# Beginning the output projection of a hybrid decoder step inside the last group's scan

### What is the reference?

```python
def trunk(x, p, pos, conv_states, ssm_states, make_attend, W):
    ...
            u = rms_norm(h, W['norm_w'][i])
            out, c_new, s_new = mamba_mixer(u, ...)
    ...
            out = attn_mixer(u, pos, attend, W['a_in_w'][j], ...)
        h = h + out
        h = ple_add(h, p[i], W['ple_w'][i], W['ple_gate_w'][i], W['ple_norm_w'][i])

def mamba_mixer(u, ...):
    proj = u @ in_w                      # z, x, B, C, dt
    ...                                  # causal conv, silu, chunked scan (ssd)
    y = y + xh * d_skip[:, None]
    y = y.reshape(b, L, D_INNER) * jax.nn.silu(z)
    yg = y.reshape(b, L, SSM_GROUPS, D_INNER // SSM_GROUPS)
    yg = yg * lax.rsqrt(jnp.mean(yg * yg, axis=-1, keepdims=True) + EPS)
    y = yg.reshape(b, L, D_INNER) * norm_w
    return y @ out_w, new_conv, h        # out_w: 2048 x 1024

def ple_add(h, p_i, ple_w_i, gate_w_i, ple_norm_i):
    gate = jax.nn.sigmoid(rms_norm(h, ple_norm_i) @ gate_w_i)
    return h + gate * (p_i @ ple_w_i)
```

### Which lines change?

Block 0 is loaded at unit 0 of the last group, into the room of the column weights and the raw columns; the late gates (`zlate`) that were kept there get room of their own. Its high and low parts are made a quarter at a time in units 3, 4, 5 and 6 of the last group, and those of block 1 whole in unit 7. The blocks 1, 2 and 3 are placed in the slots that 0, 1 and 2 had. Pieces 0 and 1 are now the first halves of tiles 0 and 1; they wait for y of groups 0 and 1 alone. In the last group the turn of y comes behind the closing of a unit, and the first half of piece 0 is multiplied between units 7 and 8. Block 5 (GATE0 + 1) now follows block 2 in its slot, and is loaded after the last piece, behind `pT0` and `plew0`. ScalarE's and VectorE's places for the parts of block 5 stay as they were.

```diff
+        zlate = placed("zlate", sb.at, [P, 3, GW])
...
-        slot_of = [SLOTS[b % 4] if b < KV0 else SLOTS[(b - KV0 + 2) % 3] for b in range(BLOCKS)]
-
-        before = [-1] * 4 + [0, 1, 2, 4, 5] + [b - 3 for b in range(KV0 + 3, BLOCKS)]
+        slot_of = [SLOTS[(b - 1) % 4 if b < GATE0 else b % 4] if b < KV0 else SLOTS[(b - KV0 + 2) % 3] for b in range(BLOCKS)]
+
+        before = [-1] * 4 + [1, 2, 3, 4, 5] + [b - 3 for b in range(KV0 + 3, BLOCKS)]
...
-        PIECES = [(t, x) for t in range(NY - 2) for x in range(2)] + [(t, x) for x in range(2) for t in (NY - 2, NY - 1)]
+        pair_of = lambda t: [(t, 0), (t + 1, 0), (t, 1), (t + 1, 1)]
+        PIECES = pair_of(0) + [(t, x) for t in (2, 3) for x in range(2)] + pair_of(NY - 2)
...
         def first_pieces(sp):
             sp.wait_ge(q["x_full"], NG * NU)
-            stored_y(sp, NY * (NG - 1) + 1)
+            stored_y(sp, 2 * NY - 1)
             load_piece(sp, 0)
             load_piece(sp, 1)
...
-            for b in (GATE0, GATE0 + 1):
-                load_block(b)
+            load_block(GATE0)
             sp.wait_ge(q["piece_done"], 2 * NY)
             sp.dma_start(pT0[:, :, :], a["pT0"]).then_inc(q["ple_landed"], 16)
             sp.dma_start(plew0[:, :, :], a["plew"][0]).then_inc(q["ple_landed"], 16)
+            load_block(GATE0 + 1)
             load_block(KV0)
...
+        def out_half(pe, n, j):
+
+            t, x = PIECES[n]
+            r = YR[t]
+            pe.wait_ge(q["piece_low"], n + 1)
+            if t >= 2:
+                pe.wait_ge(q["out_added"], t - 1)
+            return three_passes(pe, bank[0:r, 2 * (t % 2) + j, :], yh[:, n % 2, :, 0:r], yl[:, n % 2, :, 0:r], 2 * x + j, x == 0, x == 1)
...
             for n, (t, x) in enumerate(PIECES):
...
                 for j in range(2):
-                    if n == 0 and j == 1:
+                    if n == 0 and j == 0:
+                        continue
+                    if n == 1 and j == 0:
+                        turn_y(NG * NY - 2)
+                        pe.wait_ge(q["xt_ready"], NG * NU)
+                    if n == 1 and j == 1:
                         turn_y(NG * NY - 1)
-                    last = three_passes(pe, bank[0:r, 2 * (t % 2) + j, :], yh[:, n % 2, :, 0:r], yl[:, n % 2, :, 0:r], 2 * x + j, x == 0, x == 1)
+                        pe.wait_ge(q["yT_ready"], NG * NY)
+                    last = out_half(pe, n, j)
...
+                    if g == NG - 1 and u == 0:
+                        sp.wait_ge(q["item_full"], column_items(NG * CF - 1))
+                        sp.wait_ge(q["conv_done"], NG * CF)
+                        load_block(0)
                     if g == NG - 1 and u == 7:
                         first_pieces(sp)
                         load_block(2)
+                        load_block(3)
...
                     if g == NG - 1 and u == NY:
                         sp.wait_ge(q["item_full"], len(ITEMS))
-                        for b in range(2):
-                            load_block(b)
+                        load_block(1)
...
+                    if g == NG - 1 and u == 7:
+                        piece_high(act, 0)
                     if u > SPARSE + 1:
                         take_y(g * NY + tile_of(u) - 2)
...
-                    if n == NG * NU - 1:
-
-                        piece_high(act, 0)
-                        block_high(act, 0)
+                    if g == NG - 1 and SPARSE <= u < SPARSE + PARTS:
+                        block_high(act, 0, [u - SPARSE])
+                    if g == NG - 1 and u == 7:
+                        block_high(act, 1)
...
                         add_state(n)
+                        if u == 7:
+                            piece_low(dve, 0)
...
                     if u >= SPARSE:
                         gate_rows(n)
+                    if g == NG - 1 and SPARSE <= u < SPARSE + PARTS:
+                        block_low(dve, 0, [u - SPARSE])
+                    if g == NG - 1 and u == 7:
+                        block_low(dve, 1)
...
-                    if u > SPARSE + 1:
+                    if u > SPARSE + 1 and g < NG - 1:
                         turn_y(g * NY + tile_of(u) - 2)
                     close_unit(n0 + u)
+                    if u > SPARSE + 1 and g == NG - 1:
+                        turn_y(g * NY + tile_of(u) - 2)
+                    if u == NU - 2 and g == NG - 1:
+                        pe.wait_ge(q["item_taken"], len(ITEMS))
+                        out_half(pe, 0, 0)
                     if u + 2 < NU:
                         open_unit(n0 + u + 2)
```

More of the change, by code:

```diff
@@ L277, in trunk_kernel @@
         acT = placed("acT", XDT0, [P, TW])
-        zlate = placed("zlate", WX0 + 6 * 4 * KT * P, [P, 3, GW])
         sq = placed("sq", S1, [P, 3, TOK])
@@ L592, in first_pieces, with first_row @@
             sp.wait_ge(q["x_full"], NG * NU)
-            stored_y(sp, NY * (NG - 1) + 1)
+            stored_y(sp, 2 * NY - 1)
             load_piece(sp, 0)
             load_piece(sp, 1)
-        def first_inputs(sp, load_block):
+        def first_row(sp):
             sp.wait_ge(q["skip_ready"], NG * NY)
@@ L600, in first_inputs @@
             sp.wait_ge(q["gated"], NG * NY)
-            load_block(3)
             load_row(sp, 0)
@@ L616, in rest_sync @@
             sp.dma_start(plew0[:, :, :], a["plew"][0]).then_inc(q["ple_landed"], 16)
+            load_block(GATE0 + 1)
             load_block(KV0)
-            used(sp, 3)
+            used(sp, 0)
             for j, n in enumerate(("k_norm_w", "a_q_norm_w")):
@@ L808, in turn @@
             last.then_inc(q["turn_full"], 1)
+        def out_half(pe, n, j):
[5 more added lines that the diff above has]
+            return three_passes(pe, bank[0:r, 2 * (t % 2) + j, :], yh[:, n % 2, :, 0:r], yl[:, n % 2, :, 0:r], 2 * x + j, x == 0, x == 1)
         def rest_tensor(pe, turn_y):
-            turn_y(NG * NY - 2)
-            pe.wait_ge(q["item_taken"], len(ITEMS))
             pe.wait_ge(q["btok_ready"], NG * NU)
-            pe.wait_ge(q["xt_ready"], NG * NU)
             pe.wait_ge(q["cbm_ready"], NG * NU)
             for n, (t, x) in enumerate(PIECES):
[L818 to L823, removed]
-                for j in range(2):
-                    if n == 0 and j == 1:
+                for j in range(2):
+                    if n == 0 and j == 0:
[4 more added lines that the diff above has]
+                    if n == 1 and j == 1:
                         turn_y(NG * NY - 1)
-                    last = three_passes(pe, bank[0:r, 2 * (t % 2) + j, :], yh[:, n % 2, :, 0:r], yl[:, n % 2, :, 0:r], 2 * x + j, x == 0, x == 1)
+                        pe.wait_ge(q["yT_ready"], NG * NY)
+                    last = out_half(pe, n, j)
                 last.then_inc(q["piece_done"], 1)
@@ L1019, in rest_scalar @@
             for n in range(2 * NY):
-                if n:
+                if n > 1:
                     piece_high(act, n)
@@ L1460, in _ @@
             store_y(NG * NY - 2)
-            first_inputs(sp, load_block)
+            first_row(sp)
             store_y(NG * NY - 1)
@@ L1733, in _ @@
                     take_y(g * NY + NY - 2)
-                    block_high(act, 1)
+                    piece_high(act, 1)
                     take_y(g * NY + NY - 1)
@@ L1976, in _ @@
                         gate_rows(n)
+                    if g == NG - 1 and SPARSE <= u < SPARSE + PARTS:
+                        block_low(dve, 0, [u - SPARSE])
+                    if g == NG - 1 and u == 7:
+                        block_low(dve, 1)
                     if g < NG - 1 and u == 7:
                         convolve((g + 1) * CF)
-            piece_low(dve, 0)
-            block_low(dve, 0)
+            piece_low(dve, 1)
             mean_y(NG * NY - 1)
             norm_y(NG * NY - 1)
-            block_low(dve, 1)
             rest_vector(dve, chain)
```

### What does the profiler show before the change?

One profiled execution on the slowest core, in us unless ns is written; L12 is line 12 of the kernel. 1 busy time (PEld: TensorE's weight loads), 2 busy tenths in 40 slices (PEclk: granted clock), 3 DMA queues, 4 the chain that ended last, 5 costly groups with the idle time before them and its releaser, 6 DMA issues.

```text
span 1186.0 us, 16092 instructions; the slowest of 8 cores (1176.0 to 1186.0 us)
## 1 busy us (share of the span) xinstructions
PE 1132.1 (95%) x6098; PEld 911.2 (77%) x6098; DVE 718.4 (61%) x1144; ACT 554.1 (47%) x1166; POOL 245.9 (21%) x216
## 2 busy tenths in 40 slices
PE   7999999999999999999995999999999999989988
PEld 7889878897788977899673788886777666659754
DVE  6387357973579836797486612152455689957623
ACT  6244465344653456633664511151344567755422
POOL 0100256102551035500474000000002134300000
PEclk7999999999999999999996999999999999989999
DMA  8112131531215113160219622270332354560210
GB/s 251 49 54 66 31 72 47 142 78 32 71 48 156 63 35 71 46 161 5 66 45 260 176 68 75 86 254 8 121 103 103 117 196 160 200 248 12 70 71 19
DMA packets 63630, 116.67 MB, mean 98 GB/s; under 512 B 25562, under 2 KB 47522, under 8 KB 59458
## 3 DMA queue, kind: packets, MB, share of 16 engines
q1 hardware_dynamic: 63554, 115.65, 32.4%
HBM read 102.27 MB, written 13.36 MB: 98 GB/s over the span
## 4 chain that ended last, share of the span: by engine, by line
PE 47%; DVE 5%; issue 3%; ACT 2%; POOL 2%; DMA 1%; DVEq 0%; ACTq 0%; POOLq 0%
PE bank L560 12%; PE bank L561 11%; PE bank L562 11%; PE bank L849 2%; PE bank L961 2%; PE bank L807 1%; PE bank L946 1%; DVE y L1897 1%; DVE xbc L1836 1%; POOL mix L1499 1%; PE bank L2072 1%; ACT mix L1665 1%; PE bank L2074 1%; PE bank L2073 1%; PE bank L869 1%
## 5 line engine op out<-in xcount | busy, mean ns | idle before, releaser
L2072 PE MATMUL bank<-uH,wxh 128*128 128x344 f32 x536 | 178.3, 333 | 9.5 <-DVE wxl L1744 7.4
L2073 PE MATMUL bank<-uL,wxh 128*128 128x344 f32 x536 | 173.5, 324 | 0.0
L2074 PE MATMUL bank<-uH,wxl 128*128 128x344 f32 x536 | 173.5, 324 | 0.0
L1499 POOL TENSOR_TENSOR mix<-mix,cbm 128x1024 f32<-128x1024 f32 (+2 forms) x36 | 64.9, 1802 | 324.8 <-ACT mix L1665 324.7
L2072 PEld LDWEIGHTS bank<-uH,wxh 128*128 128x128 f32 x536 | 102.9, 192 | 13.9 <-issue 9.3
L2073 PEld LDWEIGHTS bank<-uL,wxh 128*128 128x128 f32 x536 | 102.8, 192 | 0.8 <-issue 0.7
L2074 PEld LDWEIGHTS bank<-uH,wxl 128*128 128x128 f32 x536 | 102.7, 192 | 0.0
L1836 DVE SCALAR_TENSOR_TENSOR xbc<-raw,cw,xbc 128x1035 f32<-128x1035 f32 x72 | 93.5, 1298 | 2.5
L551 DVE SCALAR_TENSOR_TENSOR wl<-wr,gk,wh 128x512 fp32r<-128x512 f32 x120 | 81.1, 746 | 10.7 <-ACT wh L540 10.3
L560 PE MATMUL bank<-wh,uqH 128*40 128x512 f32 (+1 forms) x200 | 80.5, 403 | 1.2 <-DVE uqL L508 1.2
L540 ACT ACTIVATE wh<-wr,gk 128x512 fp32r<-128x512 f32 x120 | 75.6, 713 | 8.3 <-DMA wr<-in_wblk 8.1
(11 more groups left out here) (308 smaller groups left out, 2585.8 us busy)
## 6 DMA issues: line engine op xcount, KB each, us to landing
wr<-in_wblk SPq DMA_DIRECT2D x21, 2048.0 KB, 10.5
wx<-in_win SPq DMA_DIRECT2D x24, 512.0 KB, 5.4
mix<-scratch_acum SPq DMA_DIRECT2D x20, 512.0 KB, 4.6
wz<-in_wz SPq DMA_DIRECT2D x4, 2048.0 KB, 12.2
scratch_yT<-yT SPq DMA_DIRECT2D x20, 256.0 KB, 4.9
yin<-scratch_yT SPq DMA_DIRECT2D x10, 512.0 KB, 4.5
h<-in_xr SPq DMA_DIRECT2D x5, 512.0 KB, 5.4
scratch_h<-h SPq DMA_DIRECT2D x5, 512.0 KB
```

Of the source, the lines that this page charges most:

```text
L1499: pool.tensor_tensor(mv, mv, over(cbm[0:r, n % 2, 0:w], r, HG, w), ALU.mult).then_inc(q["m_ready"], 1)
L2072: pe.matmul(to, wxh[:, n % 3, k, :], high, start=(k == 0), stop=False)
L2073: pe.matmul(to, wxh[:, n % 3, k, :], low, start=False, stop=False)
L2074: last = pe.matmul(to, wxl[:, n % 3, k, :], high, start=False, stop=(k == KT - 1))
```

### How long did it take before?

| | |
|---|---|
| TensorE matmul busy | 1132.1 us, 95% |
| VectorE, ScalarE, GpSimd busy | 718.4, 554.1, 245.9 us |
| three_passes with y (L560, L561, L562), 192 matmuls each | 76.3, 75.8, 75.5 us busy |
| DMA | 116.67 MB, mean 98 GB/s |
| span of a load of a 2048 KB block, median from issue to landing | 10.5 us |

### What happened to the run time?

Run time went up by 2.4%.

The changed kernel took 1221.84 us (median of 4 runs, 1220.09 to 1225.17) against 1193.86 us for the kernel before, run beside it (median of 4, 1187.88 to 1201.25): a ratio of 1.024, 95% interval [1.018, 1.0299]. It is about 28 us slower, where the prediction had 1203 us and 1211 us as its upper bound.

What follows compares the result with a forecast made beforehand. TensorE, almost without a gap from about 650 to past 780 us, was taken to carry any gain or loss to the end: 12.7 us lost less 8 gained, about 4 us slower, 1203 us; range 1191 to 1211.

Steps and rivals of the forecast that it cites:

- The gate's late block costs 12.7 us: Gate projection's start: second block lands near 802 us, delaying the third product 10.2 us, plus about 2.5 us at lower clock.
- The seam gains 8 us (5 to 12): Between last scan and output projection: turns behind closings and an early first half fill part of 13.65 us of waits.
- a split by 638 us: At the seam: the output projection's first piece, taken at 643.71 us before, was estimated to be split by 638 us.
- The quarters of block 0 go mostly into VectorE's waits: Last group's scan: the quarters add 1.15 us to VectorE in each of four units, mostly into its waits.
- The 1.15 us for a quarter: Last group's scan: time each quarter of block 0 was said to add to VectorE, in four units.
- The first piece queues behind a block of weights: At the seam: the first piece still queues behind a 2048 KB block issued near 624 us; before, behind two.
- The way that the prediction named to end not slower: At the seam: first piece lands by 632 us and the clock holds, gaining 14 us, for 1197 us.
- The sum: Whole kernel: 12.7 us lost at the gate less 8 gained at the seam, about 4 us slower, 1203 us.

Runs made afterwards that it cites:

- the first variants: The first four follow-up kernels, measured in one series; the kernel before had a median of 1204.03 us beside them.

### Why was the prediction wrong?

The main cause of the slowdown is one mistake at two places: ScalarE and VectorE work in program order, and stand at something that is not there yet, ahead of work that TensorE needs. The larger part is the second weight block of the gate. It is loaded only after the output projection's last piece, and both engines wait for it ahead of the last tiles' work. The stretch from the first to the third gate product took 15.4 us before and 25.8 to 30.5 us (median 28.4) after; with nothing moved but the split of that block, behind the third sigmoid, it was 15.4 us again on all eight cores, and the kernel took 1.0069 of the time of the kernel before [1.0004, 1.0133], instead of 1.024. The other part is the seam between the last scan and the output projection. There the stretch from the start of the last group's scan to the first gate product went from 224.0 to 234.7 us, and with four places in the programs moved there, and nothing else, it was 225.8 us.

**The gate's late block costs 12.7 us: right that it costs and through which block; the size came out partly by luck.** Measured 10.4 to 15.1 us, median 13.0. Of this TensorE's wait is 9.2 to 14.0 us, where 10.2 us were counted, and the rest, with its lower clock, 1.1 us, where 2.5 us were counted. From issue to the start of the split the block took 10.8 to 15.5 us, against 13.9 us read from the block that had that place before. The working adds the block's landing at 802 us, 5.02, 4.2 and 1.3 us to 813.4 us; they make 812.5 us, and no row stands for the other 0.9 us. One detail missed: TensorE stops one step earlier than foretold, at the last turn of h, because VectorE adds the last tile's output only behind the low parts of the late block. The chain runs through VectorE, and not only through ScalarE and its sigmoid.

**The seam gains 8 us (5 to 12): wrong, and this is the step that failed.** On the cores without a granted clock of 0.81 it lost 10.7 us in place of gaining. The estimate followed the first piece and stopped there. On core 1, whose last group starts at 564.0 us, a split by 638 us is 74 us behind that start; on the cores without 0.81 the first half of the projection began 77.1 to 80.4 us behind it, 3 to 6 us later than meant. The larger omission is that the estimate did not walk the engines' programs on to the next pieces. Piece 1 was split behind the copy of a turn that TensorE had just made: 3.3 us of waiting. The last turn of y now stood between the halves of piece 1, the splits of blocks 2 and 3 came only behind it, and the split of piece 2 behind all of them: another 5.3 us. Both waits were followed by matmuls at the lower level of the clock (1.2 GHz): on one core those after the wait for piece 1 started 0.43 us apart until 660 us, and 0.23 us apart after that. With those splits and the load of piece 2 moved ahead, and nothing else, the stretch fell to 225.8 us.

**The quarters of block 0 go mostly into VectorE's waits: wrong for the wait that follows, without effect on the seam.** TensorE waited 6.5 to 7.1 us (cores without 0.81) for VectorE's state before unit 7 closes; with nearly all of the low part of block 0 left out it was 2.3 to 4.1 us, so about 3 us of the quarters lay on VectorE's path. The whole stretch did not move for it (234.5 us), as the landing of the first piece came later anyway. The 1.15 us for a quarter were also too low for one of the four: it took 3.02 us where the others took 1.21 us (below).

**The first piece queues behind a block of weights: right.** With the gate's block split later and the programs at the seam reordered, the kernel took 0.9974 of the time of the kernel before, so these two account for the whole loss. With the first pieces loaded ahead of the weights as well (ratio 0.9945), the stretch fell from 225.1 to 221.6 us. That is 2.4 us less than the kernel before has there, and not 8. The ratio makes 6.6 us of it; where the rest of that comes from is not shown. A half of 24 matmuls moved between units 7 and 8 fills one wait, but the waits that remain, 6.6 us for the state, 3.8 us for the first piece and 3.2 us for the last turn's copy, again make 13.6 us. The way that the prediction named to end not slower, a first piece landed by 632 us for a gain of 14 us, did not come out of the earlier load: with the pieces first, core 1's was issued at 615.3 us and landed 3.6 us later, 60.6 us behind the start of its last group, where a landing by 632 us meant 68 us, and ScalarE no longer waited for it. Yet the stretch was only 2.3 us shorter on that core than in the kernel before.

**The sum.** 12.7 us lost less 8 gained are 4.7 us, or 1204 us from the base of 1199.3 us; it was given as about 4 and 1203. Measured, 13.0 and 10.7 us are both lost, about 24 us on the cores without 0.81, the slowest of which took 25.9 us more than the slowest core before. The slowest core of the profiled execution took 37.4 us more; it also had a clock of 0.81, with which its stretch at the seam was some 11 us longer than that of the others. How the 28 us between the medians divide beyond the 24 is not shown, as the executions of the kernel before, too, lie between 1187.88 and 1201.25 us. The sum took the seam's 5 to 12 us as a gain whatever came: with 5 us it gives 1207 us, and the range ended at 1211 us.

**What stays open.** Whether the change makes cores at a lower clock likelier. The one traced execution of the changed kernel has two cores at 0.81; of the other three, one has two cores with a mean clock of 0.948, and two have all four cores of a die at 0.947 to 0.955. Such cores also came in most executions of the kernel before in the next series (14 of 19). In the trace of the kernel with the gate's block split later, two cores were at 0.81 for most of the time from about 26 to 185 us, long before anything that the change touches, and half of its 10 executions had none. With a block loaded early in the kernel before, the traced execution had none, and the others had them about as often (8 of 11) as the kernel before.

### What carries over to other kernels?

When a load moves later, look not for who uses the data but for who waits for it first: an engine that splits or converts it in program order holds up all that stands behind, and moving the gate block's split behind the third sigmoid gave back all 13 us here without touching the load. When work is put into a gap on the engine that sets the end, follow each helper engine's program for the next two or three pieces of work as well; here a piece split behind a turn's copy, and a piece split behind eight quarters of weights, opened gaps of 3.3 and 5.3 us. Price such a move from the waits that would be left after it, not from the idle time before it.

### What did the runs show of the hardware that was not expected?

**A third clock level, on two cores of eight.** Beside full clock and half clock, the trace of the changed kernel shows a granted clock of 0.81 on cores 0 and 1 from about 583 to 744 us, while cores 2 and 3 of the same die had 1.00 wherever they were not at 0.50 (the mean clocks of the four are 0.948, 0.945, 0.962 and 0.968). In another execution, of which only the means are on record, cores 2 and 3 had 0.948; in two more all four cores of that die had 0.947 to 0.955. The kernel before has executions with such pairs too, in the series beside the first variants: 1200.19 us with cores 6 and 7 at 0.953 and 0.956, where its executions without them took 1186 to 1189 us. The Trainium skill, in "TensorE: Matmul & The Clock Gate", section "Part 1: The HAM clock gate", tells of a peak-current limiter that takes a whole die to 13/16 of its clock, 81.2%, once three of its cores run dense matmuls. The level agrees with the 0.81 of the trace. The reach does not: in this trace it took two cores of a die, and all eight ran dense matmuls at 1.00 for most of the time; the measurement decides.

**VectorE beside GpSimd.** A quarter of a split, 128x1024 elements each time, took 1.21 us in unit 3 and 3.02 us in unit 4 of the changed kernel. Core 5, VectorE:

```profile
596.29 1.21 DVE L549 TENSOR_TENSOR wl<-wr,wh 128x1024 fp32r<-128x1024 f32 x1
597.43 1.21 DVE L1863 TENSOR_TENSOR mix<-mix,nac 128x1024 f32<-128x1024 f32 x1
...
604.51 3.02 DVE L549 TENSOR_TENSOR wl<-wr,wh 128x1024 fp32r<-128x1024 f32 x1 [0.28 <-ACT wh L538]
```

and GpSimd of the same core:

```profile
595.95 3.60 POOL L1515 TENSOR_TENSOR xdtd<-xdt,dend 128x512 f32<-128x512 f32 x1
...
603.62 2.82 POOL L1508 TENSOR_TENSOR mix<-mix,cbm 128x1024 f32<-128x1024 f32 x1 [2.38 <-ACT mix L1674]
...
612.08 1.04 POOL L1515 TENSOR_TENSOR xdtd<-xdt,dend 128x512 f32<-128x512 f32 x1
```

Both quarters lie beside work of GpSimd. At the second VectorE paid: GpSimd's product had begun at 603.62 us and ended at 606.44, and the quarter ended 1.09 us after that, as if it had begun only then. At the first GpSimd paid: its product `xdtd` took 3.60 us against 1.04 us in unit 5, and ended 0.9 us behind VectorE's next product, which followed the quarter. Not all of that is the quarter's doing, for the kernel before has no quarter there, and the same product of unit 3 took 2.46 us on this core:

```profile
596.68 2.46 POOL L1506 TENSOR_TENSOR xdtd<-xdt,dend 128x512 f32<-128x512 f32 x1
```

The quarter thus made it 1.1 us longer. The Trainium skill, "GPSIMD Engine Reference", section "1. Specifications", has GpSimd's access to SBUF shared with VectorE, with contention for VectorE instructions that have two inputs in SBUF; these durations agree with it. The price of work put on VectorE thus depends on what GpSimd does beside it, and either of the two may pay.
